# Hybrid decoder step: the L2 normalisation of q and k moved from the projection loop into the chunk pipeline of the gated DeltaNet

## The chip, the cores and the metric

The kernel runs on all 8 cores of one Trainium2 chip. Each core handles one prompt sequence and 16 of the 128 sample sequences, with the same program and no exchange between cores. The metric is the device time in microseconds (us) of the slowest core.

## The reference, cut to what matters

Two layers, each a token mixer followed by a gated ConvFFN. The mixer of layer 0 is a gated DeltaNet with 8 heads of size 128. The lines that bear on the change:

```python
qkv_c = jax.nn.silu(causal_dwconv(conv_prev, qkv, conv_w))      # width 4, per channel
q = l2norm(q) * (GDN_DK ** -0.5)          # l2norm(x) = x * rsqrt(sum(x*x, -1) + EPS), per token and head
k = l2norm(k)
# then, in chunks of 64 tokens (8 for the sample sequences), with decay G and beta:
kk = k @ k.T ; lower = strict(beta * kk * decay) ; T = inv(I + lower)
U = T @ (v * beta) ; W = T @ (k * beta * exp(G)) ; A = (q @ k.T) * decay
# scan over the chunks:
v_new = U - W @ S ; o = (q * exp(G)) @ S + A @ v_new ; S = S * exp(G_last) + k_dec.T @ v_new
```

The mixer of layer 1 is a causal pooling mixer. Both are untouched by the change except for the norm of q and k.

## The kernel before, in words

`SUPER` cuts a core's tokens into three super tiles: 592 prompt tokens and the 128 sample tokens; 704 prompt tokens; 768 prompt tokens. `run_super` takes each through the DeltaNet (`gdn`), the FFN, the pooling mixer, the second FFN and the final norm. Activations lie transposed, channels on partitions and tokens on the free axis. Prompt segments are cut into two tiles (296, 352 or 384 tokens in the three super tiles); the sample segment is one tile of 128.

**Projection loop** of `gdn`: eight units `u` of four 128-channel groups `fc`. Units 0 and 1 make q, 2 and 3 make k, 4 and 5 make v, 6 and 7 make the gate z. For each group and token tile TensorE (PE) runs 8 matmuls into a PSUM bank, ACT copies the bank to the buffer `ex`, GpSimd (POOL) copies a halo of three columns into it first, VectorE (DVE) runs the four-tap convolution (one TENSOR_SCALAR at L341, three SCALAR_TENSOR_TENSOR at L346), and ACT applies SiLU one tile later (`tail`) and writes bf16 into `QKVZ`. Eight PSUM banks rotate, so PE can run up to eight tiles ahead. The weights of unit `u` are in slot `u % 3`; `ld_win(u + 2)` is issued on POOL's queue at the start of unit `u`.

At the end of each of the units 0 to 3, still inside the loop over `u`, stands the norm: `nstage1` squares a tile of `QKVZ` (DVE) and multiplies it by a 128x128 matrix of ones (PE), `nstage2` takes Ln and Exp of the result (ACT) and multiplies the tile in place (DVE). That is 12 tiles a unit in the first super tile and 8 in the others, 112 in all, with at most two tiles in flight.

**Chunk stage** of `gdn`, behind a barrier: the jobs are one chunk of 16 tokens and 9 of 64, then 16 sample chunks of 8 tokens (super tile 1), 11 chunks of 64 (super tile 2) and 12 of 64 (super tile 3). `chunk_A` prepares a chunk, independently of the others: decays, k k', the triangular inverse by repeated squaring, W. `chunk_B` applies the state S, one chunk after the other. Both are generators; what lies between two `yield`s is a stage. The order of the program is made by the `while nextB < N` loop, a round at a time: one stage of the current `chunk_B`, then one stage of each of up to three running `chunk_A`s (`NA = 3`). At most four chunks may be between the start of A and the end of B. `chunk_A` takes 17 calls for a chunk of 64 tokens (16 `yield`s and the end) and 14 for one of 8; `chunk_B` takes 6. Each engine runs its instructions in this order.

```
while nextB < N:
    ... start chunk_A in free slots, if nextA < nextB + NC_
    ... one next() of actB
    ... one next() of every chunk_A in actA
```

After another barrier the output projection follows.

Synchronisation is by one semaphore per engine and one per DMA stream. `Prog.emit` writes a `wait_ge` for each dependency whose value is higher than any this queue has waited for. A DMA that overwrites a weight slot depends on every matmul that read it, so it is preceded by up to one wait for each of them: 96 in the first super tile (12 tiles x 8), 64 in the others.

Every operation is issued through helpers, so its line is the helper's: L321 and L323 matmul, L326 transpose, L334 ACT, L337 tensor_tensor, L341 tensor_scalar, L346 scalar_tensor_tensor, L352 copies, L355 DMA. `pb` is PSUM and `arena` the working memory in SBUF.

Of the kernel before, what the change touches and what calls it, by code (L numbers as in the profile page):

```python
# [6 lines left out]
F32 = mybir.dt.float32  # L7
BF16 = mybir.dt.bfloat16
ALU = mybir.AluOpType
AF = mybir.ActivationFunctionType  # L10
# [8 lines left out]
EPS = 1e-6  # L19
# [226 lines left out]
class Builder:  # L246
# [257 lines left out]
    def gdn(self, st):  # L504
# [4 lines left out]
        QKVZ, _ = self.A([128, 32, NT], BF16)  # L509
# [9 lines left out]
        sqh = [self.A([128, 512], BF16) for _ in range(3)]  # L519
        rin = [self.A([128, 512], F32) for _ in range(2)]  # L520
# [16 lines left out]
        for tile in st.tiles():  # L537
            seg, t0, n = tile
            c0 = seg.off + t0
# [16 lines left out]
        qk_list = []  # L556
        for u in range(8):
            wt, twt = wsl[u % 3]
            if u + 2 < 8:
                ld_win(u + 2)  # L560
            for j in range(4):
                fc = u * 4 + j
                kind = fc // 8
                prev_ext = None
                for tile in st.tiles():
                    seg, t0, n = tile
                    c0 = seg.off + t0
                    pb, tpb = self.bank()
                    for kc in range(8):
                        self.mm(pb[:, 0:n], wt[:, kc, j * 128:(j + 1) * 128], xn[:, kc, c0:c0 + n], [twt, xnt(kc, tile)[1]], [tpb],  # L570
                                start=(kc == 0), stop=(kc == 7))
                    dst = QKVZ[:, fc, c0:c0 + n]
                    tdst = self.tok("qkvz", self.phase_id, fc, c0)
                    if kind == 3:
                        self.act(self.V(seg, dst), self.V(seg, pb[:, 0:n]), AF.Silu, [tpb], [tdst])
                        continue
                    ex, tex = ext[self.rr("ext", [0, 1, 2])]
                    if seg.kind == "S":
                        self.cp("pool", self.ext_halo(seg, ex, 3), SHG[:, fc, :].rearrange("p (s r) -> p s r", r=3), [tSHG], [tex])
                    elif t0 == 0:  # L580
                        self.cp("pool", ex[:, 0:3], self.HG[:, fc, :], [self.tok("HG")], [tex])
                    else:
                        pe_, tpe_, pn = prev_ext
                        self.cp("pool", ex[:, 0:3], pe_[:, pn:pn + 3], [tpe_], [tex])
                    self.cp("act", self.ext_dst(seg, ex, 3, n), self.V(seg, pb[:, 0:n]), [tpb], [tex])
                    prev_ext = (ex, tex, n)
                    if seg.kind == "S":
                        self.cp("pool", SHG[:, fc, :].rearrange("p (s r) -> p s r", r=3), self.ext_tail(seg, ex, 3, n), [tex], [tSHG])
                    elif t0 + n == seg.n:
                        self.cp("pool", self.HG[:, fc, :], ex[:, n:n + 3], [tex], [self.tok("HG")])  # L590
                    ac, tac = acc[self.rr("acc", [0, 1])]
                    av = self.V(seg, ac[:, 0:n])
                    self.ts("dve", av, self.ext_tap(seg, ex, 3, 0, n), self.vcol("gcw", 0 * 24 + fc), ALU.mult, [tex, self.tC], [tac])
                    for tap in (1, 2, 3):
                        self.stt(av, self.ext_tap(seg, ex, 3, tap, n), self.vcol("gcw", tap * 24 + fc), av, ALU.mult, ALU.add, [tex, tac, self.tC], [tac])

                    def tail(dst=dst, tdst=tdst, ac=ac, tac=tac, n=n):
                        self.act(dst, ac[:, 0:n], AF.Silu, [tac], [tdst])
                    if pend:
                        pend.pop(0)()  # L600
                    pend.append(tail)
                    if kind < 2:
                        qk_list.append((kind, dst, tdst, n))
            while pend:
                pend.pop(0)()
            def nstage1(item):
                kind, dst, tdst, n = item
                sh, tsh = sqh[self.rr("sqh", [0, 1, 2])]
                self.tt("dve", sh[:, 0:n], dst, dst, ALU.mult, [tdst], [tsh])
                pb2, tpb2 = self.bank()  # L610
                self.mm(pb2[:, 0:n], self.ones_1[:], sh[:, 0:n], [tsh, self.tC], [tpb2])
                return pb2, tpb2

            def nstage2(item, pb2, tpb2):
                kind, dst, tdst, n = item
                ri, tri_ = rin[self.rr("rin", [0, 1])]
                self.act(ri[:, 0:n], pb2[:, 0:n], AF.Ln, [tpb2], [tri_], bias=EPS)
                self.act(ri[:, 0:n], ri[:, 0:n], AF.Exp, [tri_], [tri_], scale=-0.5, bias=(self.lnq[:, 0:1] if kind == 0 else None))
                self.tt("dve", dst, dst, ri[:, 0:n], ALU.mult, [tdst, tri_], [tdst])
            inflight = []  # L620
            for item in qk_list:
                inflight.append((item,) + nstage1(item))
                if len(inflight) > 2:
                    nstage2(*inflight.pop(0))
            while inflight:
                nstage2(*inflight.pop(0))
            qk_list = []
        if hasS:
            for fc in range(24):
# [70 lines left out]
        for tile in st.tiles():  # L700
            seg, t0, n = tile
            c0 = seg.off + t0
# [7 lines left out]
    def alloc_chunk_bufs(self, which):  # L710
        b = {}
        def a(name, shape, dt):
            b[name] = self.A(shape, dt)
        if which == "A":
            a("gbt", [64, 40], F32)
            for nm in ("Gt", "eG", "nbG", "nb", "dGl", "eGl"):
                a(nm, [64, 8], F32)
            a("Dm", [64, 512], F32); a("Du", [64, 512], F32); a("Dl", [64, 512], F32); a("eGbc", [128, 512], F32)
            b["rhsG"] = b["Dl"]
            a("Lneg", [64, 512], BF16); a("M0", [64, 512], BF16)  # L720
            a("QTa", [64, 512], BF16); a("QTb", [64, 512], BF16)
            a("kbgn", [64, 1024], BF16)
        elif which == "C":
            a("PQa", [64, 1024], BF16); a("PQb", [64, 1024], BF16); a("At", [64, 512], BF16)
            a("kd", [64, 1024], BF16); a("vb", [64, 1024], BF16)
            a("nWT", [128, 512], BF16); a("qdT", [128, 512], BF16); a("gtc", [128, 8], F32)
        else:
            a("vn", [64, 1024], BF16); a("sqo", [64, 1024], BF16); a("on", [64, 1024], BF16)
            a("Stmp", [128, 1024], F32); a("ss", [64, 8], F32); a("rs", [64, 8], F32)
        return b  # L730
# [10 lines left out]
    def chunk_A(self, job, QKVZ, GB, tGB, TA, CA):  # L741
        kind, c0, L, sidx = job
        B = dict(TA); B.update(CA)
        tC = self.tC
        Q = lambda h: QKVZ[:, h, c0:c0 + L]
        K = lambda h: QKVZ[:, 8 + h, c0:c0 + L]
        Vv = lambda h: QKVZ[:, 16 + h, c0:c0 + L]
        h3 = lambda ap: ap.rearrange("p (h l) -> p h l", l=L)
        hd = lambda ap: ap.rearrange("p (h d) -> p h d", d=128)
        W8 = 8 * L  # L750
        pg, tpg, ipg = self.bacq()
        self.tr(pg[0:L, 0:40], GB[0:40, c0:c0 + L], self.idf[0:40, 0:40], [tGB, tC], [tpg])
        gbt, tgbt = B["gbt"]
# [6 lines left out]
        rhsG, trG = B["rhsG"]  # L760
        self.tt("pool", h3(rhsG[0:L, 0:W8]), tri.unsqueeze(1).to_broadcast([L, 8, L]), g_tm.unsqueeze(2).to_broadcast([L, 8, L]),
                ALU.mult, [tgbt, tC], [trG])
# [8 lines left out]
        pG, tpG, ipG = self.bacq()  # L771
        self.mm(pG[:, 0:W8], self.ones_f[0:L, :], rhsG[0:L, 0:W8], [trG, tC], [tpG])
        self.act(eG[0:L, :], Gt[0:L, :], AF.Exp, [tGt], [teG])
# [3 lines left out]
        Dm, tDm = B["Dm"]; Du, tDu = B["Du"]; Dl, tDl = B["Dl"]; eGbc, teGbc = B["eGbc"]  # L777
# [6 lines left out]
        pk, tpk, ipk = self.bacq()  # L784
        pkb = pk[:].bitcast(BF16)
        for h in range(8):
            self.tr(pkb[0:L, h * 128:(h + 1) * 128], K(h), self.idb[:], [tC], [tpk])
        pv, tpv, ipv = self.bacq()
        pvb = pv[:].bitcast(BF16)
        for h in range(8):  # L790
# [15 lines left out]
        self.act(Dl[0:L, 0:W8], Dl[0:L, 0:W8], AF.Exp, [tDl], [tDl], scale=-1.0)  # L806
        pkk, tpkk, ipkk = self.bacq()
        for h in range(8):
            self.mm(pkk[0:L, h * L:(h + 1) * L], K(h), K(h), [], [tpkk])
        pkq, tpkq, ipkq = self.bacq()  # L810
        for h in range(8):
            self.mm(pkq[0:L, h * L:(h + 1) * L], K(h), Q(h), [], [tpkq])
        qdT, tqd = B["qdT"]
        self.tt("pool", h3(qdT[:, 0:W8]), QKVZ[:, 0:8, c0:c0 + L], h3(eGbc[:, 0:W8]), ALU.mult, [teGbc], [tqd])
        yield
        self.tt("pool", h3(Dl[0:L, 0:W8]), h3(Dl[0:L, 0:W8]), nb[0:L, :].unsqueeze(2).to_broadcast([L, 8, L]), ALU.mult,
                [tDl, tnb], [tDl])
# [36 lines left out]
        for k in range(1, nlev):  # L854
# [10 lines left out]
            for half in range(2):  # L865
                pp, tpp, ipp = self.bacq()
                for hh in range(4):
                    h = half * 4 + hh
# [459 lines left out]
```

How the kernel before makes its waits and increments, by code:

```python
            def run(e, engobj):  # L127
                seen = {}
                for o in prog.ops[e]:
                    for d in o.deps:
                        if d.is_dma:
                            key, val, sem = ("d", d.dma_sem), d.dma_val, dsem[d.dma_sem]
                        else:
                            key, val, sem = ("e", d.eng), d.ms, esem[d.eng]
                        if seen.get(key, 0) >= val:
                            continue
                        seen[key] = val
                        engobj.wait_ge(sem, val)
                    ins = o.fn(engobj)
                    if DEBUG_MAP is not None:
                        try:
                            DEBUG_MAP[str(ins.ins.name)] = o.where
                        except Exception as ex:
                            DEBUG_MAP["err"] = repr(ex)
                    if o.is_dma:
                        ins.then_inc(dsem[o.dma_sem], 16)
                    elif o.ms:
                        ins.then_inc(esem[e], 1)
                if e == "sp":
                    for k, st in prog.streams.items():
                        engobj.wait_ge(dsem[k], 16 * st[1])
```

## Time and profile before

| | us |
|---|---|
| time, median of 2 runs | 4060.79 (4059.79 to 4061.79) |
| the profiled execution's own time | 4081.27 |
| its span (core 7, the slowest) | 4079.0 |
| spans of all cores | 4020.2 to 4079.0 |

| engine | busy us | share of the span |
|---|---|---|
| PE matmul | 2669.3 | 65% |
| DVE | 2238.8 | 55% |
| ACT | 1622.7 | 40% |
| POOL | 1127.5 | 28% |

The profile is that of one execution on core 7. No engine is near full over the whole span, because the stages have different limits: each has to be read by its own window. Times of the rows are microseconds from the start of the span.

### The profile page before, as it was taken

The numbers are of one execution on the slowest core, as the hardware profiler recorded it, in microseconds if no ns is written. First come the engines' busy times: TensorE is split into PE (matmuls) and PEld (weight loads), VectorE is DVE, ScalarE is ACT, GpSimd is POOL, SyncE is SP. The second block draws the span as 40 slices with busy tenths as digits, with TensorE's granted clock in tenths as the row PEclk, the third lists the DMA queues.
The fourth block names the chain that finished last, engine by engine and source line by source line (L and its number), as shares of the span: only waits on it lengthen the run. The fifth ranks groups of instructions, "written<-read, shape, count | busy, mean of one in ns | idle before, by whom it ended". The sixth has DMA issues, their size and how long they took to land.

```text
span 4079.0 us, 73943 instructions; the slowest of 8 cores (4020.2 to 4079.0 us)
## 1 busy us (share of the span) xinstructions
PE 2669.3 (65%) x19333; PEld 1751.9 (43%) x19333; DVE 2238.8 (55%) x4514; ACT 1622.7 (40%) x3808; POOL 1127.5 (28%) x2107
## 2 busy tenths in 40 slices
PE   4467876657764777348775882884457875883776
PEld 2245655435442545225663551453225663441434
DVE  3665666536634662376663744741675763743672
ACT  3544433325602561254441631631544442630561
POOL 1113322213224331112331325321113331324331
PEclk9565555567765767666555775876776556986888
DMA  3210002244443444320003661671320003561654
GB/s 71 32 22 12 2 22 63 73 64 54 60 51 48 53 57 59 71 40 12 1 1 47 74 72 17 82 79 59 53 32 2 2 2 57 73 63 12 77 60 67
DMA packets 351548, 183.68 MB, mean 45 GB/s; under 512 B 143036, under 2 KB 346044, under 8 KB 350907
## 3 DMA queue, kind: packets, MB, share of 16 engines
q0 software_dynamic: 310656, 137.10, 27.8%
q1 hardware_dynamic: 40482, 41.87, 3.5%
q8 instruction: 166, 2.72, 0.3%
q14 instruction: 244, 2.00, 0.2%
HBM read 295.00 MB, written 21.03 MB: 77 GB/s over the span
## 4 chain that ended last, share of the span: by engine, by line
PE 49%; issue 13%; DVE 13%; ACT 11%; POOL 6%; DMA 5%; DVEq 1%; POOLq 1%; ACTq 0%; SPq 0%
PE pb L323 38%; ACT arena L334 10%; DVE arena L346 6%; PE pb L326 6%; PE pb L321 5%; POOL arena L337 5%; DVE arena L337 4%; DMA arena<-xp 2%; DVE arena L341 1%; DMA arena<-w_out 1%; POOL arena L352 1%; DMA arena<-w_up 1%; DMA arena<-w_in 1%; DVE arena L951 1%; ACT L334 1%
## 5 line engine op out<-in xcount | busy, mean ns | idle before, releaser
L323 PE MATMUL pb<-arena 128*128 128x352 bf16 (+12 forms) x14880 | 1977.6, 302 | 624.2 <-ACT arena L334 351.9
L323 PEld LDWEIGHTS pb<-arena 128*128 128x128 bf16 (+7 forms) x14880 | 1319.0, 118 | 1300.4 <-issue 798.9
L334 ACT ACTIVATE arena<-pb 128x296 f32<-128x296 f32 (+16 forms) x1986 | 821.3, 425 | 1107.0 <-POOL arena L352 311.9
L346 DVE SCALAR_TENSOR_TENSOR arena<-arena,vecs_sb 128x296 f32<-128x296 f32 (+3 forms) x1736 | 918.7, 543 | 357.6 <-ACT arena L334 237.5
L337 DVE TENSOR_TENSOR arena<-pb,arena 64x256 bf16<-64x256 f32 (+13 forms) x863 | 467.8, 571 | 184.9 <-PE pb L323 83.1
L334 ACT ACTIVATE arena<-arena 128x296 f32<-128x296 f32 (+13 forms) x891 | 364.6, 418 | 352.1 <-DVE arena L346 204.0
L334 ACT ACTIVATE arena<-pb,vecs_sb 128x296 f32<-128x296 f32 (+3 forms) x616 | 378.6, 615 | 23.5 <-DVE arena L337 21.5
L334 ACT ACTIVATE arena<-xT 128x296 bf16<-128x296 f32 (+3 forms) x140 | 64.6, 461 | 707.6 <-POOL arena L337 640.6
L337 DVE TENSOR_TENSOR arena<-arena 128x296 bf16<-128x296 f32 (+10 forms) x589 | 258.6, 455 | 98.2 <-ACT arena L334 93.9
L352 POOL COPY arena<-arena 128x2 f32<-128x2 f32 (+4 forms) x576 | 173.6, 302 | 498.6 <-ACT arena L334 345.0
L337 DVE TENSOR_TENSOR xT<-pb,xT 128x296 f32<-128x296 f32 (+3 forms) x168 | 81.4, 484 | 412.2 <-PE pb L323 412.2
L346 DVE SCALAR_TENSOR_TENSOR arena<-xT,vecs_sb,arena 128x296 bf16<-128x296 f32 (+7 forms) x280 | 156.0, 613 | 262.6 <-ACT arena L334 257.5
L326 PE MATMUL pb<-cst,arena 128*128 128x128 f32 (+13 forms) x609 | 133.7, 358 | 171.1 <-DMA arena<-xp 69.0
L323 PE MATMUL pb<-arena,ones_m 128*128 128x296 bf16 (+3 forms) x280 | 78.6, 460 | 249.0 <-ACT arena L334 239.2
L337 POOL TENSOR_TENSOR arena<-arena 128x512 bf16<-128x512 bf16 (+15 forms) x194 | 213.1, 1108 | 68.1 <-ACT arena L334 54.5
L337 POOL TENSOR_TENSOR arena<-xT 128x296 bf16<-128x296 f32 (+3 forms) x140 | 102.4, 737 | 392.2 <-ACT arena L334 204.0
L323 PE MATMUL pb<-arena,ones 128*128 128x296 bf16 (+3 forms) x112 | 43.1, 425 | 240.2 <-DVE arena L337 192.1
L326 PEld LDWEIGHTS pb<-cst,arena 128*128 128x128 f32 (+13 forms) x609 | 88.5, 180 | 216.6 <-issue 211.9
L326 PE MATMUL pb<-idb,arena 128*64 128x128 bf16 (+7 forms) x1568 | 136.8, 258 | 42.8 <-DVE arena L337 41.9
L352 POOL COPY HF<-arena 128x2 f32<-128x2 f32 x264 | 62.8, 238 | 362.8 <-ACT arena L334 362.8
L323 PEld LDWEIGHTS pb<-arena,ones_m 128*128 128x128 bf16 x280 | 34.7, 137 | 289.0 <-issue 274.5
L355 POOL DMA_DIRECT2D arena<-w_up x132 | 115.8, 883 | 147.8 <-PE pb L323 79.4
(64 smaller groups left out, 1743.1 us busy)
## 6 DMA issues: line engine op xcount, KB each, us to landing
arena<-w_up POOLq DMA_DIRECT2D x132, 512.0 KB, 8.1
arena<-w_down POOLq DMA_DIRECT2D x48, 704.0 KB, 7.9
arena<-w_in POOLq DMA_DIRECT2D x24, 1024.0 KB, 9.7
arena<-st_rec SPq DMA_DIRECT2D x16, 512.0 KB, 5.0
o_srec<-arena SPq DMA_DIRECT2D x16, 512.0 KB, 3.5
yp<-arena SPq DMA_DIRECT2D x14, 512.0 KB, 2.7
arena<-xp SPq DMA_DIRECT2D x13, 512.0 KB
arena<-w_out POOLq DMA_DIRECT2D x6, 1024.0 KB, 8.3
```

Of the source, the lines that this page charges most:

```text
L321: self.P.op("pe", lambda e: e.matmul(out, lhsT=lhsT, rhs=rhs, start=start, stop=stop, skip_group_check=True), r, w)
L323: self.P.op("pe", lambda e: e.matmul(out, lhsT=lhsT, rhs=rhs, start=start, stop=stop), r, w)
L326: self.P.op("pe", lambda e: e.transpose(out=out, in_=in_, identity=ident), r, w)
L334: self.P.op("act", lambda e: e.activation(out=out, in_=in_, func=func, **kw), r, w)
L337: self.P.op(eng, lambda e: e.tensor_tensor(out=out, in0=in0, in1=in1, op=op), r, w)
L341: self.P.op(eng, lambda e: e.tensor_scalar(out=out, in0=in0, scalar1=s1, scalar2=None, op0=op0), r, w)
L346: self.P.op("dve", lambda e: e.scalar_tensor_tensor(out=out, in0=in0, scalar=scalar, in1=in1, op0=op0, op1=op1), r, w)
L352: self.P.op(eng, lambda e: e.tensor_copy(out=out, in_=in_), r, w)
L355: self.P.op(q, lambda e: e.dma_start(out=out, in_=in_), r, w, stream=stream)
L951: self.P.op("dve", lambda e, o=ss[0:L, :], i=hd(sqo[0:L, :]): e.tensor_reduce(out=o, in_=i, axis=AX.X, op=ALU.add), [tsq], [tss])
```

## The change

The norm at the end of the units 0 to 3 is taken out of the projection loop, so that `QKVZ` holds q and k without it. `chunk_A` gets three stages in front, which compute it for the chunk's own 8 x L columns of q and of k (L is the chunk's length; 512 columns for 64 tokens). The squares and the results of Ln and Exp use the buffers `Dl`, `Dm` and `Du` of the slot, which grow from 64 to 128 partitions. A token `tqk` orders the readers of k and q in `chunk_A` after the norm.

```diff
@@ gdn, inside the loop over u
             while pend:
                 pend.pop(0)()
-            def nstage1(item):
-                kind, dst, tdst, n = item
-                sh, tsh = sqh[self.rr("sqh", [0, 1, 2])]
-                self.tt("dve", sh[:, 0:n], dst, dst, ALU.mult, [tdst], [tsh])
-                pb2, tpb2 = self.bank()
-                self.mm(pb2[:, 0:n], self.ones_1[:], sh[:, 0:n], [tsh, self.tC], [tpb2])
-                return pb2, tpb2
-
-            def nstage2(item, pb2, tpb2):
-                kind, dst, tdst, n = item
-                ri, tri_ = rin[self.rr("rin", [0, 1])]
-                self.act(ri[:, 0:n], pb2[:, 0:n], AF.Ln, [tpb2], [tri_], bias=EPS)
-                self.act(ri[:, 0:n], ri[:, 0:n], AF.Exp, [tri_], [tri_], scale=-0.5, bias=(self.lnq[:, 0:1] if kind == 0 else None))
-                self.tt("dve", dst, dst, ri[:, 0:n], ALU.mult, [tdst, tri_], [tdst])
-            inflight = []
-            for item in qk_list:
-                inflight.append((item,) + nstage1(item))
-                if len(inflight) > 2:
-                    nstage2(*inflight.pop(0))
-            while inflight:
-                nstage2(*inflight.pop(0))
             qk_list = []
@@ alloc_chunk_bufs
-            a("Dm", [64, 512], F32); a("Du", [64, 512], F32); a("Dl", [64, 512], F32); a("eGbc", [128, 512], F32)
+            a("Dm", [128, 512], F32); a("Du", [128, 512], F32); a("Dl", [128, 512], F32); a("eGbc", [128, 512], F32)
@@ chunk_A
+        tqk = self.tok("qkn", self.phase_id, c0)
+        Q3 = QKVZ[:, 0:8, c0:c0 + L]
+        K3 = QKVZ[:, 8:16, c0:c0 + L]
+        Dm, tDm = B["Dm"]; Du, tDu = B["Du"]; Dl, tDl = B["Dl"]
+        sqv = Dl.bitcast(BF16)
+        sqk, sqq = sqv[:, 0:W8], sqv[:, 512:512 + W8]
+        self.tt("dve", h3(sqk), K3, K3, ALU.mult, [], [tDl])
+        self.tt("dve", h3(sqq), Q3, Q3, ALU.mult, [], [tDl])
+        yield
+        pn, tpn, ipn = self.bacq()
+        self.mm(pn[:, 0:W8], self.ones_1[:], sqk, [tDl, tC], [tpn])
+        self.act(Dm[:, 0:W8], pn[:, 0:W8], AF.Ln, [tpn], [tDm], bias=EPS)
+        self.brel(ipn)
+        pn2, tpn2, ipn2 = self.bacq()
+        self.mm(pn2[:, 0:W8], self.ones_1[:], sqq, [tDl, tC], [tpn2])
+        self.act(Du[:, 0:W8], pn2[:, 0:W8], AF.Ln, [tpn2], [tDu], bias=EPS)
+        self.brel(ipn2)
+        yield
+        self.act(Dm[:, 0:W8], Dm[:, 0:W8], AF.Exp, [tDm], [tDm], scale=-0.5)
+        self.act(Du[:, 0:W8], Du[:, 0:W8], AF.Exp, [tDu], [tDu], scale=-0.5, bias=self.lnq[:, 0:1])
+        self.tt("dve", K3, K3, h3(Dm[:, 0:W8]), ALU.mult, [tDm], [tqk])
+        self.tt("dve", Q3, Q3, h3(Du[:, 0:W8]), ALU.mult, [tDu], [tqk])
+        yield
         pg, tpg, ipg = self.bacq()
...
-            self.tr(pkb[0:L, h * 128:(h + 1) * 128], K(h), self.idb[:], [tC], [tpk])
+            self.tr(pkb[0:L, h * 128:(h + 1) * 128], K(h), self.idb[:], [tC, tqk], [tpk])
...
-            self.mm(pkk[0:L, h * L:(h + 1) * L], K(h), K(h), [], [tpkk])
+            self.mm(pkk[0:L, h * L:(h + 1) * L], K(h), K(h), [tqk], [tpkk])
...
-            self.mm(pkq[0:L, h * L:(h + 1) * L], K(h), Q(h), [], [tpkq])
+            self.mm(pkq[0:L, h * L:(h + 1) * L], K(h), Q(h), [tqk], [tpkq])
...
-        self.tt("pool", h3(qdT[:, 0:W8]), QKVZ[:, 0:8, c0:c0 + L], h3(eGbc[:, 0:W8]), ALU.mult, [teGbc], [tqd])
+        self.tt("pool", h3(qdT[:, 0:W8]), QKVZ[:, 0:8, c0:c0 + L], h3(eGbc[:, 0:W8]), ALU.mult, [teGbc, tqk], [tqd])
```

## Rows read from the trace of the kernel before

**Rows 1.** Page, part 1: busy us (share of the span) xinstructions.

```profile
PE 2669.3 (65%) x19333; PEld 1751.9 (43%) x19333; DVE 2238.8 (55%) x4514; ACT 1622.7 (40%) x3808; POOL 1127.5 (28%) x2107
```

**Rows 2.** Windows of core 7, super tile 2: units 0-3, units 4-5, chunk stage.

```profile
core 7: us, PE busy (x) PEld busy (x) DVE busy (x) ACT busy (x) POOL busy (x), PEclk, DMA share, GB/s
...
1709.90:1835.80 125.90, 49.25 (x236) 25.25 (x237) 91.67 (x193) 67.57 (x136) 15.33 (x51) 0.66 0.22 34
1835.80:1876.70 40.90, 34.62 (x182) 19.33 (x180) 33.34 (x64) 14.37 (x31) 7.25 (x24) 0.79 0.17 27
...
1892.90:2167.60 274.70, 208.78 (x2076) 164.38 (x2076) 178.66 (x319) 129.10 (x298) 94.99 (x77) 0.51 0.01 1
```

**Rows 3.** Timeline, DVE, unit 0 to 1 of super tile 1 (start, duration, idle before).

```profile
112.62 1.26 DVE L346 SCALAR_TENSOR_TENSOR arena<-arena,vecs_sb 128x128 f32<-128x128 f32 x3
113.80 0.67 DVE L337 TENSOR_TENSOR arena<-arena 128x296 bf16<-128x296 bf16 x3
...
128.22 0.38 DVE L341 TENSOR_SCALAR arena<-arena,vecs_sb 128x296 f32<-128x296 f32 x1 [0.72 <-ACT arena L334]
```

**Rows 4.** Timeline, DVE: first instruction of units 0, 4, 5, three super tiles.

```profile
90.08 0.35 DVE L341 TENSOR_SCALAR arena<-arena,vecs_sb 128x296 f32<-128x296 f32 x1
...
241.72 0.37 DVE L341 TENSOR_SCALAR arena<-arena,vecs_sb 128x296 f32<-128x296 f32 x1 [0.76 <-ACT arena L334]
...
270.99 0.38 DVE L341 TENSOR_SCALAR arena<-arena,vecs_sb 128x296 f32<-128x296 f32 x1 [5.49 <-ACT arena L334]
...
1709.91 0.38 DVE L341 TENSOR_SCALAR arena<-arena,vecs_sb 128x352 f32<-128x352 f32 x1
...
1835.83 0.40 DVE L341 TENSOR_SCALAR arena<-arena,vecs_sb 128x352 f32<-128x352 f32 x1 [1.13 <-ACT arena L334]
...
1857.54 0.40 DVE L341 TENSOR_SCALAR arena<-arena,vecs_sb 128x352 f32<-128x352 f32 x1 [2.50 <-ACT arena L334]
...
2882.64 0.40 DVE L341 TENSOR_SCALAR arena<-arena,vecs_sb 128x384 f32<-128x384 f32 x1
...
3013.62 0.42 DVE L341 TENSOR_SCALAR arena<-arena,vecs_sb 128x384 f32<-128x384 f32 x1 [1.29 <-ACT arena L334]
...
3036.69 0.42 DVE L341 TENSOR_SCALAR arena<-arena,vecs_sb 128x384 f32<-128x384 f32 x1 [2.92 <-ACT arena L334]
```

**Rows 5.** Timeline, POOL: weight load issued at the start of unit 5.

```profile
269.31 0.87 POOL L355 DMA_DIRECT2D arena<-w_in  x1 [6.42 <-issue]
...
1855.81 0.87 POOL L355 DMA_DIRECT2D arena<-w_in  x1 [4.22 <-PE pb L323]
```

**Rows 6.** Windows: one 64-token chunk, one sample chunk (columns as Rows 2).

```profile
2042.30:2065.70 23.40, 19.24 (x192) 15.15 (x192) 16.45 (x30) 11.60 (x27) 8.67 (x7) 0.50 0.01 1
...
689.20:705.00 15.80, 10.48 (x147) 7.95 (x143) 9.88 (x23) 5.03 (x18) 4.48 (x9) 0.50 0.24 68
```

**Rows 7.** Waits, 400 to 540 us: us in total, times, longest.

```profile
PE pb L323 <- DVE arena L352: 13.8, 6, 2.5
...
PE pb L323 <- ACT arena L334: 10.6, 6, 1.8
...
PE pb L323 <- DVE arena L337: 2.6, 6, 1.6
```

**Rows 8.** Prices of the norm's instructions: page part 5; groups; DVE timeline.

```profile
L323 PE MATMUL pb<-arena,ones 128*128 128x296 bf16 (+3 forms) x112 | 43.1, 425 | 240.2 <-DVE arena L337 192.1
...
L334 ACT ACTIVATE arena<-pb 128x384 f32<-128x384 f32 x80 | 38.1, 477 | 13.8 <-PE pb L323 11.0 <-POOL arena L352 2.8
...
L334 ACT ACTIVATE arena<-arena,lnq 128x384 f32<-128x384 f32 x16 | 9.8, 615 | 1.5
...
2902.64 0.89 DVE L337 TENSOR_TENSOR arena<-arena 128x384 bf16<-128x384 bf16 x3
...
2911.89 0.56 DVE L337 TENSOR_TENSOR arena<-arena 128x384 bf16<-128x384 bf16 x1 [0.25 <-ACT arena L334]
```

**Rows 9.** Timeline of the chunk stage: POOL and DVE side by side.

```profile
2061.87 1.14 POOL L337 TENSOR_TENSOR arena<-arena,idb 64x512 bf16<-64x512 bf16 x1 [7.24 <-ACT arena L334]
2061.93 1.10 DVE L337 TENSOR_TENSOR arena<-arena 64x8 f32<-64x8 f32 x1 [0.43 <-ACT arena L334]
...
2081.95 0.15 DVE L341 TENSOR_SCALAR arena<-arena 64x8 f32<-64x8 f32 x1
```

## The prediction

> **What bounds the kernel now.** I read the page first. No engine is above 65% over the span [rows 1], so there is no one bound, and the two stages that the change touches have to be read by windows. In [rows 2] they differ. In units 0 to 3 of the projection PE is busy for 49.25 of 125.90 us and DVE for 91.67; in units 4 and 5, which have the same convolution and no norm, DVE is busy for 33.34 of 40.90. In the chunk stage PE is busy for 208.78 of 274.70 us at a granted clock of 0.51, DVE for 178.66. So the projection is paced by DVE and the chunk stage mostly by PE, at the lower of its clock levels (1.2 GHz).
>
> Next the timeline of DVE at the end of a unit. The last convolution of unit 0 begins at 112.62; from 113.80 the norm runs, and the first convolution of unit 1 begins only at 128.22 [rows 3]. The queues are in order: PE's matmuls of unit 1 stand behind the matmuls with ones, which wait for DVE's squares, and those wait for DVE's own earlier multiplications, which wait for ACT. The norm therefore empties the pipeline at the end of each of four units, in three super tiles.
>
> The chunk stage repeats exactly: 23.40 us for a 64-token chunk with PE busy for 19.24, DVE for 16.45, ACT for 11.60 and POOL for 8.67 [rows 6]. PE's missing 4.2 us are hops: it waits for DVE and ACT to take a result out of PSUM, (13.8 + 10.6 + 2.6) / 6 = 4.5 us a chunk [rows 7]. One B takes 6 rounds and one A 17 in three slots, 5.7 a chunk, so B's six rounds set the order, at 23.4 / 6 = 3.9 us a round.
>
> **What the change removes.** The kernel has a model of a q or k unit without its norm: unit 4. The first instructions of units 0, 4 and 5 [rows 4] give, for the three super tiles,
> - 1: four units with the norm 241.72 - 90.08 = 151.64; four without 4 x (270.99 - 241.72) = 117.08; difference 34.6
> - 2: 1835.83 - 1709.91 = 125.92; 4 x (1857.54 - 1835.83) = 86.84; difference 39.1
> - 3: 3013.62 - 2882.64 = 130.98; 4 x (3036.69 - 3013.62) = 92.28; difference 38.7
>
> Together **112.4 us off the path**. The table loads between SiLU and Ln lie inside these intervals and are no term of their own. The pause is not removed whole: DVE still stands idle for 5.49 us before unit 5 of super tile 1 and for 2.50 and 2.92 in the others [rows 4]. What is late there is POOL: before the load of the next weights its queue stands for 6.42 and 4.22 us [rows 5], which is 0.067 us for each of the 96 and 64 `wait_ge` that stand before it, and the halo copy is behind that DMA. Today this runs beside the norm; afterwards it shows at four more boundaries in each super tile. The difference above has it in already. PE has room: 64 matmuls of 384 columns at 1.2 GHz are 64 x 0.32 = 20.5 us in a unit of 23.07.
>
> **What it adds.** For a 64-token chunk, four DVE instructions, four on ACT and two on PE, of 512 columns. Three squares of 384 columns take 0.89 us and a multiplication 0.56 [rows 8]; in proportion 0.40 and 0.75, so 2.3 us for two of each on DVE. ACT: 0.477 and 0.615 for 384 columns [rows 8]; I take 0.6 for 512 columns of Ln and 0.65 as the mean of the two Exp, 2.5 us in all. PE: 425 ns in the mean of 313 columns, 0.70 in proportion; 512 / 1.2 GHz is 0.43; I take 0.5, 1.0 us for two. No DMA is added. The two matmuls wait for squares of the round before. The multiplications wait for ACT's Exp in the same stage, and behind them on DVE stand the evacuations of the slots that follow in the round; for those PE waits.
>
> _Steady chunks._ Below, the cost is PE's streaming alone, 0.9 us a chunk, if DVE's 7 idle us and ACT's 11.8 take the rest. Above, it is everything end to end: 2.3 + 2.5 + 1.0 = 5.8 us. Between them I go by rounds: A now takes 20 calls, 20 / 3 = 6.67 rounds a chunk, so A's slots set the order instead of B. The work in a round hardly changes (PE 20.2 / 6.67 = 3.0 us against 3.2; DVE 18.7 / 6.67 = 2.8 against 2.7), so a round should still take 3.9 us: 26.0 us a chunk, **+2.6**. It is nearer the lower end because PE is the busiest engine and gets least. There are 24 such intervals (7, 8 and 9; I leave out the first and the last, which are short), so 24 x 2.6 = 62.4 us.
>
> _Filling._ Behind each barrier three slots start together, with nothing beside them. ACT is the longest: 3 x 2.5 = 7.6 us, with 0.9 for the first square and matmul and 0.7 for the last multiplication 9.2 us, twice; in super tile 1, where one of the three chunks has 16 tokens, 7.8. Together 26.2 us; at least 18, if the decays' first stages run beside it, at most 33.
>
> _Sample chunks._ 15.80 us with PE at 10.48 and DVE at 9.88 [rows 6]. A takes 17 calls instead of 14, 5.67 rounds, still under B's 6, so the order stays. The ten instructions have 64 columns, some 0.2 us each. Nothing at best; 2.0 at most; I take 0.8, x 16 = 12.8 us.
>
> **Sum.** -112.4 + 62.4 + 26.2 + 12.8 = **-11 us**. The sum stands against the profiled execution, 4081.3 us (span 4079.0 and 2.3 around it): 4070. That execution is 20.5 us above the median of the runs, so in those terms 4050 us. Two per cent, about what a measurement of this kernel can tell from no change, is 81 us.
>
> **A rule against the change.** A DVE instruction on 64x8 elements with both inputs in SBUF took 1.10 us and ended with the POOL instruction beside it, which began 0.06 us earlier and took 1.14; a tensor_scalar of the same size took 0.15 [rows 9]. All four new DVE instructions have two inputs in SBUF, while nearly all of DVE's present work in the chunk stage reads PSUM. POOL is busy for 37% of a chunk [rows 6]. The Trainium skill (SBUF — State Buffer, section Who interferes with whom) says that a DVE instruction with two SBUF inputs and a GpSimd one that reads SBUF exclude each other, the later one blocked until the first ends; by that rule the trace agrees. It gives a rival of its own, next.
>
> **Rivals.**
> - _DVE held up by POOL (slower)._ Each of the four meets a POOL instruction with a chance of 0.37 and then waits for about half of its mean 1.24 us or more: some 0.25 us each, 1 us a chunk, and POOL waits in turn for up to 2.3 us. Place: the third new stage, where DVE already waits for ACT and PE waits for DVE behind it. It decides when DVE's additions stop fitting in its 7 idle us, that is when they and ACT's lie on the path. Price at the upper end: 24 x 5.8 + 33 + 32 = 204 us against 112, so +92 and 4150 us. For it: the rows on the lock, and hops that PE already waits on. Against it: DVE has 30% left. The change costs more than it gives from (112.4 - 39) / 24 = 3.1 us a chunk; it is slower by over 2% only from (193 - 39) / 24 = 6.4 on with those other terms, or from (193 - 65) / 24 = 5.4 with the dear ones.
> - _Nearly all hidden (faster)._ The new stages fill the gaps of PE's hops: 24 x 0.9 + 18 + 3 = 43 us against 112, so -69 and about 3991. For it: no engine is full, and POOL's waits do not matter today. Against it: PE at 82% has the least room, and the extra rounds come with hops of their own. Beyond 2% it goes only if a chunk stays at 23.4 us and the rest costs under 31.
> - _The gain of the projection does not come._ Units 0 to 3 might become bound by PE, if the granted clock stays at 1.2 GHz and PE loses the head start that the norm gave it. Against it: unit 4 and 5 ran at 0.79 [rows 2] and one after the other without norm. Price: half of the 112, so +45, 4107 us.
>
> **Chances.** Forecast (a chunk at 24.9 to 27.2 us, 4010 to 4080) 0.5; hidden 0.25; DVE held up 0.2; projection 0.05. Both signs have weight, since the two large terms nearly cancel: the range runs to near the hidden case and into the held-up one, 3990 to 4105. Faster by over 2% is the outer part of the hidden case, 0.06; slower by over 2% the outer part of the two slower ones, 0.06; within 2% 0.88.
>
> **What would show it.** In the profile after: units 0 to 3 with the period of unit 4 (29.3, 21.7 and 23.1 us), with 5.5, 2.5 and 2.9 us of DVE idle before each behind the weight load on POOL; no table load between SiLU and Ln inside the units; in the chunk stage intervals of about 26 us in place of 23.4, alternating, since 20 rounds for three chunks have no common step with six; sample chunks at 16.6; the first chunk of a super tile done about 9 us later after the barrier; some of the squares and multiplications stretched until a POOL instruction ends. I am wrong if a chunk stays under 24.5 or goes beyond 27.5 us, or if the units keep a pause of more than 8 us.

## The result: 3.9% slower, and the profile after

The changed kernel takes 4214.17 us in the median, against 4062.37 of the kernel before on the same chips; the ratio is 1.0389, with a 95% interval of 1.0357 to 1.0421. I had forecast 4050, with a range of 3990 to 4105. Ratios leave out the clearly longer executions, in which the cores of one die show a lower granted clock; over the cores of an undisturbed die the mean span is 4026 us before and 4176 after. The projection gave what was forecast; the chunk stage cost 2.6 times what was forecast for it.

The profiled execution (core 3, span 4229.0 us) first. Page, part 1, answers to [rows 1]:

```profile
PE 2680.9 (63%) x19319; PEld 1732.3 (41%) x19319; DVE 2326.0 (55%) x4486; ACT 1570.3 (37%) x3756; POOL 1139.2 (27%) x2107
```

PE has nearly the same work (2669.3 us before) in a longer span, so what was added is waiting. Timeline of DVE, first instructions of the units 0 and 4, super tiles 1, 2 and 3, answering to [rows 4]:

```profile
89.22 0.35 DVE L341 TENSOR_SCALAR arena<-arena,vecs_sb 128x296 f32<-128x296 f32 x1
...
206.52 0.38 DVE L341 TENSOR_SCALAR arena<-arena,vecs_sb 128x296 f32<-128x296 f32 x1 [5.49 <-ACT arena L334]
...
1751.66 0.38 DVE L341 TENSOR_SCALAR arena<-arena,vecs_sb 128x352 f32<-128x352 f32 x1
...
1839.88 0.40 DVE L341 TENSOR_SCALAR arena<-arena,vecs_sb 128x352 f32<-128x352 f32 x1 [2.79 <-ACT arena L334]
...
2962.29 0.40 DVE L341 TENSOR_SCALAR arena<-arena,vecs_sb 128x384 f32<-128x384 f32 x1
...
3053.92 0.42 DVE L341 TENSOR_SCALAR arena<-arena,vecs_sb 128x384 f32<-128x384 f32 x1 [2.63 <-ACT arena L334]
```

The four units take 117.3, 88.2 and 91.6 us in place of 151.6, 125.9 and 131.0: 111.4 us gained, and the pauses behind POOL's waits stand where they were expected.

Timeline of DVE in the chunk stage of super tile 2: the last instruction of `chunk_B`, once per chunk. The distance from one to the next is called the interval of a chunk below.

```profile
2059.05 0.73 DVE L346 SCALAR_TENSOR_TENSOR arena<-pb,vecs_sb,arena 128x512 bf16<-128x512 bf16 x1
...
2091.21 0.73 DVE L346 SCALAR_TENSOR_TENSOR arena<-pb,vecs_sb,arena 128x512 bf16<-128x512 bf16 x1
...
2120.53 0.73 DVE L346 SCALAR_TENSOR_TENSOR arena<-pb,vecs_sb,arena 128x512 bf16<-128x512 bf16 x1
...
2153.80 0.73 DVE L346 SCALAR_TENSOR_TENSOR arena<-pb,vecs_sb,arena 128x512 bf16<-128x512 bf16 x1
```

Intervals of 32.2, 29.3 and 33.3 us, 31.6 in the mean, where 23.4 stood and 26.0 was forecast. They are a surer measure than the whole time: in every kernel, the mean of six of them in super tile 2 is the same on all eight cores within 0.15 us. Windows of these three chunks and of one sample chunk answer to [rows 6]:

```profile
2059.10:2153.80 94.70, 62.18 (x573) 46.26 (x573) 61.70 (x101) 41.27 (x93) 26.78 (x21) 0.50 0.00 1
...
702.10:720.00 17.90, 10.99 (x143) 8.22 (x143) 12.71 (x27) 5.40 (x22) 4.47 (x9) 0.50 0.22 60
```

Per chunk PE is busy for 20.7 of 31.6 us: 10.8 idle, where it was 4.2. DVE 20.6, ACT 13.8. No engine is a bound. The waits in the same stretch (us in total, times, longest), beside [rows 7]:

```profile
PE pb L323 <- ACT arena L334: 18.2, 10, 4.2
...
PE pb L326 <- DVE arena L337: 9.7, 3, 4.1
...
PE pb L323 <- DVE arena L337: 2.4, 4, 0.8
PE pb L323 <- DVE arena L352: 1.2, 2, 0.9
```

Over three chunks that is 32.4 us with the smaller lines, 10.8 a chunk. The first line is the largest and grew the most: 6.1 us a chunk for ACT, where it was 1.8 [rows 7]; 1.4 of it stands before the new matmuls with ones. The second line is new: once per chunk PE's transposes wait 3.2 us for DVE. Groups of PE in the stretch say which ones they are; the tiles of 64x128 are the output `on` of `chunk_B`:

```profile
L323 PE MATMUL pb<-arena,ones 128*128 128x512 bf16 x6 | 3.6, 593 | 4.1 <-ACT arena L334 4.1
...
L326 PE MATMUL pb<-idb,arena 64*128 64x64 bf16 x24 | 1.7, 234 | 9.7 <-DVE arena L337 9.7
```

And the new instructions themselves. Filling of super tile 2, with POOL idle, then the squares in the steady state with POOL beside them:

```profile
1894.88 2.69 DVE L337 TENSOR_TENSOR arena<-arena 128x512 bf16<-128x512 bf16 x6 [13.55 <-ACT arena L334]
1902.24 4.29 DVE L337 TENSOR_TENSOR arena<-arena 128x512 bf16<-128x512 bf16 x6 [4.67 <-ACT arena L334]
...
2099.99 3.04 DVE L337 TENSOR_TENSOR arena<-arena 128x512 bf16<-128x512 bf16 x2
...
2100.14 2.60 POOL L337 TENSOR_TENSOR arena<-arena,cst 64x512 f32<-64x512 f32 x2 [4.58 <-DVE arena L337]
```

Undisturbed, a square takes 2.69 / 6 = 0.45 and a multiplication 4.29 / 6 = 0.72 us. Two squares beside POOL took 3.04, until 0.3 us after POOL's two instructions were through.

From first to last, the three chunk stages grew by 98.7, 80.0 and 84.3 us, 263 in all: filling 42 (12.2, 15.5, 14.0 until the first chunk is through), 64-token chunks 197, sample chunks 24, each counted until its last chunk is through. Less the projection's 111, that is the 152 us measured.

### The profile page after: what moved, and what is told of

It reads as the page before. It is cut to its first block, busy times and chain, and to the rows that moved or that the text cites. A ratio compares the mean times of both kernels' runs of the same rounds, so it can differ in the third digit from the quotient of the medians.

```text
span 4229.0 us, 73570 instructions; the slowest of 8 cores (4162.3 to 4229.0 us)
## 1 busy us (share of the span) xinstructions
PE 2680.9 (63%) x19319; PEld 1732.3 (41%) x19319; DVE 2326.0 (55%) x4486; ACT 1570.3 (37%) x3756; POOL 1139.2 (27%) x2107
## 4 chain that ended last, share of the span: by engine, by line
PE 45%; DVE 15%; issue 15%; ACT 11%; POOL 6%; DMA 5%; POOLq 1%; DVEq 1%; ACTq 0%; SPq 0%
PE pb L323 35%; ACT arena L334 11%; DVE arena L346 6%; PE pb L326 5%; DVE arena L337 5%; PE pb L321 5%; POOL arena L337 5%; DMA arena<-xp 2%; DVE arena L341 1%; DVE arena L953 1%; DMA arena<-w_out 1%; POOL arena L352 1%; DMA arena<-w_up 1%; POOLq L138 1%; DVEq L138 1%
## 5 line engine op out<-in xcount | busy, mean ns | idle before, releaser
L323 PE MATMUL pb<-arena 128*128 128x352 bf16 (+14 forms) x14880 | 1986.7, 300 | 778.5 <-ACT arena L334 529.8
L323 PEld LDWEIGHTS pb<-arena 128*128 128x128 bf16 (+7 forms) x14880 | 1297.8, 117 | 1476.8 <-issue 990.2
L334 ACT ACTIVATE arena<-pb 64x256 bf16<-64x256 f32 (+18 forms) x1972 | 809.7, 427 | 1243.9 <-POOL arena L352 348.5
L334 ACT ACTIVATE arena<-arena 128x296 f32<-128x296 f32 (+14 forms) x884 | 359.7, 419 | 407.8 <-DVE arena L346 242.0
L337 DVE TENSOR_TENSOR arena<-arena 128x512 bf16<-128x512 bf16 (+9 forms) x561 | 298.5, 535 | 83.6 <-ACT arena L334 61.1
L352 POOL COPY arena<-arena 128x2 f32<-128x2 f32 (+4 forms) x576 | 182.7, 318 | 378.6 <-ACT arena L334 252.4
L326 PE MATMUL pb<-idb,arena 128*64 128x128 bf16 (+8 forms) x1568 | 138.6, 258 | 202.2 <-DVE arena L337 154.5
L326 PEld LDWEIGHTS pb<-idb,arena 128*64 128x64 bf16 (+8 forms) x1568 | 118.3, 135 | 218.2 <-issue 216.1
```

The lines of the kernel that those rows point to most:

```text
L323: self.P.op("pe", lambda e: e.matmul(out, lhsT=lhsT, rhs=rhs, start=start, stop=stop), r, w)
L326: self.P.op("pe", lambda e: e.transpose(out=out, in_=in_, identity=ident), r, w)
L334: self.P.op("act", lambda e: e.activation(out=out, in_=in_, func=func, **kw), r, w)
L337: self.P.op(eng, lambda e: e.tensor_tensor(out=out, in0=in0, in1=in1, op=op), r, w)
L352: self.P.op(eng, lambda e: e.tensor_copy(out=out, in_=in_), r, w)
```

## The experiments

Theories. **Order**: the 20 calls instead of 17 change which stages share a round, and how many rounds a chunk takes; an in-order queue pays for that whatever the stages hold. **Work**: the ten instructions and their waits. **Lock**: of the work, what DVE and POOL cost each other. A ratio is to the kernel before, measured beside it. The last table gives the intervals of all kernels.

**Three empty stages.**

```diff
 # kernel before, chunk_A
+        yield
+        yield
+        yield
         pg, tpg, ipg = self.bacq()
```

> The kernel before with three empty stages (three more yields and no instruction) in front of chunk_A: the same work, only the order in the queues changes. Theory O (order: 20 calls instead of 17 push B's rhythm from 6 rounds a chunk to 6.67 and spoil an order in which the slots' stages happened to fit): most of the 8 us that a 64-token chunk gained in the changed kernel (23.4 to about 31.6) is here already, so 27 to 30 us a chunk, sample chunks unchanged at 15.8, 4150 to 4230 us in all. Theory W (work: the ten new instructions and their waits in the queues): the rounds merely carry less work each, a chunk stays at 23.4 to 24.5 us, 4060 to 4090 us.

4200.3 us, 1.0325 (1.0230 to 1.0420); the four executions spread from 4150.21 to 4207.16, so the intervals tell more. Timeline of DVE, the same instruction:

```profile
2033.03 0.73 DVE L346 SCALAR_TENSOR_TENSOR arena<-pb,vecs_sb,arena 128x512 bf16<-128x512 bf16 x1
2062.49 0.73 DVE L346 SCALAR_TENSOR_TENSOR arena<-pb,vecs_sb,arena 128x512 bf16<-128x512 bf16 x1
2089.43 0.73 DVE L346 SCALAR_TENSOR_TENSOR arena<-pb,vecs_sb,arena 128x512 bf16<-128x512 bf16 x1
2113.90 0.73 DVE L346 SCALAR_TENSOR_TENSOR arena<-pb,vecs_sb,arena 128x512 bf16<-128x512 bf16 x1
```

29.5, 26.9 and 24.5 us, 26.9 in the mean, the same rhythm of long and short as in the changed kernel, with not one instruction added. Worked through, the loop starts the chunks of B 6, 6 and 8 rounds apart once `chunk_A` takes 20 calls, and the 8 falls on the longest interval. What PE waits for in these three chunks:

```profile
PE pb L323 <- ACT arena L334: 13.6, 7, 3.0
PE pb L323 <- DVE arena L337: 6.1, 3, 3.3
PE pb L326 <- DVE arena L337: 1.8, 3, 1.2
```

So 4.5 us a chunk for ACT and 0.6 for the transposes are there already, without the norm's instructions. Order costs 3.5 us a chunk by itself, and 1.4 a sample chunk, where I had expected none. It is not "most of the 8": work has its own share.

**The same work, no extra calls.** Squares beside the first old stage, matmuls and Ln beside the second, Exp and multiplications beside the third; the squares go to `kbgn`, which is free until then.

```diff
 # changed kernel: the three stages in front go, their instructions come behind
 # those of the old stages 1, 2 and 3
+        sqv, tsqv = B["kbgn"]
+        ... squares
         yield
...
+        ... matmuls with ones, Ln
         yield
...
+        ... Exp, multiplications
         yield
```

> The changed kernel with the same norm instructions, but issued beside the first three old stages of chunk_A instead of in three stages in front (the squares in the buffer kbgn), so that chunk_A takes 17 calls again. Theory O: a 64-token chunk falls back to 24.5 to 26.5 us, and with the 112 us gained in the projection the kernel comes to 3990 to 4050 us. Theory W: the same instructions cost the same, about 31 us a chunk, 4190 to 4230 us.

4051.8 us, 0.9986 (0.9947 to 1.0025), 27.3 us a chunk. So nearly the whole 3.9% goes with the place of the same ten instructions. The chunk is above the 24.5 to 26.5 that theory order gave: beside the old stages, work costs 3.9.

**No norm at all.** The kernel before with the norm of q and k left out; SiLU of q and k has a scale of 0.05 to keep the recurrence bounded.

```diff
-            ... nstage1, nstage2 and their loop
-                        self.act(dst, ac[:, 0:n], AF.Silu, [tac], [tdst])
+                        self.act(dst, ac[:, 0:n], AF.Silu, [tac], [tdst], scale=sc)
```

> The kernel before with the norm of q and k left out altogether (SiLU of q and k gets a scale of 0.05 so that the recurrence stays bounded): what the removal alone gives. Both theories: units 0 to 3 take 29.3, 21.7 and 23.1 us as in the changed kernel, the chunk stages stay as they were at 23.4 and 15.8 us, in all 112 us less than before, 3940 to 3960 us. If the changed clock or the lost head start of PE cost something elsewhere, less is gained.

3948.18 us, 0.9726 (0.9650 to 0.9801): by the ratio 111 us of 4051.5, with an interval from 81 to 142. The trace is sharper: the four units take 117.3, 86.6 and 91.2 us, 113 less than before. Chunks at 23.4 and 15.8 us. The first term of the sum stands.

**No new DVE instruction with two SBUF inputs.** In the changed kernel, ACT makes the squares and Exp writes to PSUM; the lines for k are shown, those for q are alike.

```diff
-        self.tt("dve", h3(sqk), K3, K3, ALU.mult, [], [tDl])
+        self.act(h3(sqk), K3, AF.Square, [], [tDl])
...
-        self.act(Dm[:, 0:W8], Dm[:, 0:W8], AF.Exp, [tDm], [tDm], scale=-0.5)
-        self.tt("dve", K3, K3, h3(Dm[:, 0:W8]), ALU.mult, [tDm], [tqk])
+        self.act(px[:, 0:W8], Dm[:, 0:W8], AF.Exp, [tDm], [tpx], scale=-0.5)      # px: PSUM
+        self.tt("dve", K3, K3, h3(px[:, 0:W8]), ALU.mult, [tpx], [tqk])
```

> The changed kernel with no new DVE instruction of two SBUF inputs: the squares are made by ACT, and Exp writes to PSUM, so that the multiplications read one operand there. ACT gets 1.2 us more a chunk, DVE 0.8 less. Theory L (DVE and POOL hold each other up): a 64-token chunk falls from about 31.6 to 28 to 29.5 us, 4130 to 4170 us. Theory O: nothing much changes, 31 to 32 us a chunk, 4200 to 4235 us.

4156.83 us, 1.0252 (1.0163 to 1.0341), 30.0 us a chunk: 1.6 less, the slow end of what theory lock gave. It helps and does not explain the loss.

**One empty stage in front.** As the first, with one `yield`.

> The kernel before with one empty stage in front of chunk_A: 18 calls, which still fit three slots and four chunks in six rounds of B, but every stage of A now runs one round later against B. Theory R (rate: what costs is that A's slots set more than six rounds a chunk): a 64-token chunk stays at 23.4 us and the total within 15 us of the kernel before. Theory P (phase: what costs is which stages share a round): some other figure, 24 to 26 us a chunk, 20 to 70 us more in all; then the 15.8 us of a sample chunk move as well.

24.3 us a chunk and 16.5 a sample chunk. The profiled execution took 4073.42 us, with a mean span of its cores of 4062 us against the 4026 before; it is the fastest of five by 43 us (median 4130.92), there is no ratio, and the intervals carry the verdict. Still six rounds a chunk, still no work: phase alone, that is which stages share a round, costs 0.9 and 0.7 us.

**Three empty stages at the end.**

```diff
         CA["Tt"] = (Ttv, tTt)
         yield
+        yield
+        yield
+        yield
```

> The kernel before with three empty stages at the end of chunk_A: 20 calls as with three in front. Theory R: the same 26.9 us a 64-token chunk as there. Sample chunks: B sets six rounds in both, so theory R has 15.8 us, as before the change; theory P has 15.8 too, since A's stages keep their place against the start of the chunk, or 17.2 as with three in front if any shift does it. In all 4120 to 4160 us.

4077.34 us, 1.0070 (1.0033 to 1.0107). 28.8, 21.8 and 23.2 us, 24.6 in the mean, and 15.8 a sample chunk. So 20 calls cost 1.2 us without a shift in front, and the shift of A's stages against B's the other 2.3 of the 3.5. The 1.2 is not the number of rounds alone: with 20 calls the pairing of A's stages with B's also changes from chunk to chunk, and these two were not told apart. In the sample chunks, where the number does not matter, all 1.4 is shift. Theory R alone is refuted, and my estimate of 26.9 with it.

**Both remedies**, place and engines: the norm beside the old stages, squares by ACT and Exp to PSUM.

> Both remedies together: the norm beside the first three old stages (17 calls), squares by ACT and Exp to PSUM. If the waits on POOL are what the work costs beyond its length, a 64-token chunk falls from 27.3 to 25.3 to 26 us and the total to 3990 to 4020 us; if ACT, which gets 1.2 us more a chunk, takes their place, it stays at 27 us and 4050 us.

4020.67 us, 0.9932 (0.9895 to 0.9970), 25.9 us a chunk: the first expectation for the chunk, its total missed by less than 1 us.

**Exp one stage earlier.**

```diff
         self.act(Dm[:, 0:W8], px[:, 0:W8], AF.Ln, [tpx], [tDm], bias=EPS)
...
+        self.act(px[:, 0:W8], Dm[:, 0:W8], AF.Exp, [tDm], [tpx], scale=-0.5)
         yield
...
         yield
...
-        self.act(px[:, 0:W8], Dm[:, 0:W8], AF.Exp, [tDm], [tpx], scale=-0.5)
         self.tt("dve", K3, K3, h3(px[:, 0:W8]), ALU.mult, [tpx], [tqk])
```

> As the run before this, but Exp is issued one stage earlier, right behind Ln, so that DVE's multiplications no longer wait for ACT in the same round; their two PSUM banks are held over one stage. If hops inside a round are what costs, another 0.5 to 1.5 us a 64-token chunk, 3970 to 4000 us; if only the length of the work counts, the same as that run within 10 us.

4060.94 us, 1.0032 (0.9990 to 1.0075), 26.9 us: slower by 1.0 a chunk than the run before. One hop less inside a round, and four ACT instructions in a row where two stood. Both expectations missed. Which instruction is late behind them I did not trace.

**Squares on POOL**, the rest as both remedies.

> The norm beside the first three old stages, Exp to PSUM, and the squares on POOL instead of ACT (which took 25.9 us a 64-token chunk in the run with both remedies). Two squares of 512 columns are about 2.3 us a chunk on an engine that is idle for 60% of it, and ACT gets 1.2 us back. If ACT's length mattered there: 25 to 25.5 us a chunk, 3995 to 4015 us. If the squares on POOL delay its other instructions (decays, S times its factor) or meet DVE: 26 to 27 us, 4020 to 4050 us.

4016.44 us, 0.9940 (0.9905 to 0.9975), 25.9 us: no difference that can be told. Either ACT's 1.2 us were slack there, or the squares cost as much on POOL; this run alone does not say which.

**Only Exp to PSUM**, in the changed kernel.

> The changed kernel with Exp to PSUM alone, the squares left on DVE: it splits the 1.7 us a 64-token chunk that both changes gave together (31.6 to 29.9). If the multiplications were the ones that met POOL, nearly all of it is here, 29.9 to 30.3 us, 4150 to 4165 us; if the squares did, 31 us and 4190 us or more.

4190.46 us, 1.0353 (1.0295 to 1.0411), 31.4 us. So 0.2 of the 1.6 us belongs to the multiplications and 1.4 to the squares, which take 2.2 us a chunk in this kernel (6.7 us for 6 in three chunks), against 0.9 undisturbed. Taking the squares off DVE ends both their length and their wait; the two were not told apart.

**A tiny instruction beside POOL.** In the sample chunks with three empty stages, the 8x8 negation of beta on DVE is stretched by POOL's two instructions (timeline):

```profile
689.28 1.03 POOL L352 CAST arena<-arena 128x1024 bf16<-128x1024 f32 x1
...
689.72 2.47 DVE L341 TENSOR_SCALAR arena<-arena 8x8 f32<-8x8 f32 x1
...
690.28 1.89 POOL L337 TENSOR_TENSOR arena<-arena 128x1024 f32<-128x1024 f32 x1
```

It looked like the whole cost of the shift. The test was to do it on ACT:

```diff
-        self.ts("dve", nb[0:L, :], beta, -1.0, ALU.mult, [tgbt], [tnb])
+        self.act(nb[0:L, :], beta, AF.Copy, [tgbt], [tnb], scale=-1.0)
```

> The kernel before with three empty stages in front, and one tiny instruction moved: the negation of beta (8x8 or 64x8 elements, SBUF to SBUF) is done by ACT instead of DVE. With the empty stages in front it took 2.47 us on DVE in every sample chunk, beside POOL's instructions, against 0.15 before. Theory C (the new pairing of stages costs because it puts SBUF instructions of DVE beside POOL's): a sample chunk falls from 17.2 back to 15.8 to 16.3 us, a 64-token chunk from 26.9 by 0.3 to 1 us, 25 to 40 us less in all. Theory Q (the pairing costs through PE's and ACT's order; DVE's wait is slack): both stay within 0.2 us of 17.2 and 26.9.

4150.73 us, 1.0256 (1.0220 to 1.0292), inside the interval of the run with three empty stages; chunks 26.9 and 17.2, not moved. But part of the stretch only moved on. Groups of DVE in eight sample chunks (655 to 793 us), the product of beta with exp(G) that follows, with the negation on DVE and then on ACT:

```profile
L337 DVE TENSOR_TENSOR arena<-arena 8x8 f32<-8x8 f32 x8 | 1.2, 155 | 0.8
...
L337 DVE TENSOR_TENSOR arena<-arena 8x8 f32<-8x8 f32 x8 | 10.0, 1248 | 8.9 <-ACT arena L334 8.9
```

Negation and product together fell from 2.6 to 1.2 us a sample chunk, and in the 64-token chunks from 1.8 to 0.5, with both intervals where they were: that much was slack, and theory C is refuted for the 64-token chunks. In the sample chunks 1.2 us beside POOL were left, so there it is refuted only in part; the trace speaks against it too, since DVE stands idle for about 1 us behind the product, waiting for PE. What PE waits for in the same stretch:

```profile
PE pb L323 <- DVE arena L337: 20.6, 8, 2.6
```

2.6 us in every chunk. The order in the queue explains such a wait: two of A's evacuations of 1024 columns and B's reduction, 1.2 us each, stand on DVE right before the sum that PE waits for. That this is the cause was read, not tried. Nor is it the cost as it stands: with the smaller lines PE waits for 6.8 us a sample chunk here, and it waited for 5.4 before the change, 4.7 of them for ACT.

**The best version.** Both remedies, the negation on ACT and its product with exp(G) on POOL.

> The version with both remedies (25.9 us a 64-token chunk, 16.5 a sample chunk) with the negation of beta on ACT and its product with exp(G) (64x8, two SBUF inputs, 1.1 us beside POOL) on POOL itself. By theory C another 0.5 to 1 us a 64-token chunk and 0 to 0.7 a sample chunk: 3980 to 4005 us. By theory Q unchanged, 4012 to 4022 us.

4010.87 us, 0.9937 (0.9904 to 0.9970), 25.4 us a chunk: 0.5 less. Here, unlike in the run before, the stretched product is off DVE too (1.1 us a chunk with both remedies, in three chunks of super tile 2). The sample chunks did not move, and neither theory gave this total. In the whole time it can't be told from both remedies alone; against the kernel before it is 0.6% faster.

| kernel | calls | 64-token chunk, us | sample chunk, us |
|---|---|---|---|
| before; no norm | 17 | 23.4 | 15.8 |
| one empty stage in front | 18 | 24.3 | 16.5 |
| three empty at the end | 20 | 24.6 | 15.8 |
| three empty in front; the same with negation on ACT | 20 | 26.9 | 17.2 |
| changed | 20 | 31.6 | 17.6 |
| changed, Exp to PSUM | 20 | 31.4 | 17.6 |
| changed, no two SBUF inputs | 20 | 30.0 | 17.6 |
| beside | 17 | 27.3 | 16.5 |
| beside, Exp early | 17 | 26.9 | 17.0 |
| beside, remedies; with squares on POOL | 17 | 25.9 | 16.5 |
| best version | 17 | 25.4 | 16.5 |

## Why the prediction was wrong, step by step

- **What is removed: right.** 112.4 us forecast, 111.4 in the trace, 113 in that of the kernel without norm. A neighbouring unit of the same loop was the model for it, with the pause that POOL's waits leave.
- **Steady chunks: this step failed.** +2.6 us a chunk forecast, +8.2 measured. "The work in a round hardly changes, so a round should still take 3.9 us" took order and work as two readings of one cost, to be chosen between. They add: order 3.5 (20 calls 1.2, shift in front 2.3), work 3.9, together 7.4. That leaves 0.8 of the 8.2 that neither shows alone; the work was priced beside the old stages, and that it costs the same in stages of its own is an assumption. A round took 94.7 / 20 = 4.7 us in place of 3.9. For the empty stages alone 3.9 was nearly right, 80.9 / 20 = 4.0. The upper bound of 5.8 held the work end to end and nothing for the order, so it was no bound.
- **Why a round had been cheap.** The kernel before ran a period of exactly six rounds, in which each stage of A always met the same stage of B, and PE was idle for only 4.2 of 23.4 us. I read "repeats exactly" off the trace and did not ask what the repetition was worth. One empty stage already cost 0.9 us.
- **Sample chunks: failed the same way.** "So the order stays" confused the number of rounds, which did stay at six, with the pairing, which moved by three stages: 1.4 of the 1.8 us, where I had put 0.8 for everything.
- **Filling:** 26 forecast, 42 measured. In super tile 2, 11.6 us pass until the old first stage starts (rows above), more than my 9.2; the other 3.9 came later in the fill and were not split. With three empty stages in front the fill is as long as before (63.1 us in super tile 2), so all of it is work.
- **DVE held up by POOL:** seen rightly, and weighed rightly as not the whole. The four instructions take 3.9 us a chunk instead of 2.3, so 1.6 against my 1.0; moving the squares to ACT and Exp to PSUM gave back 1.4 to 1.6 in either order. The rival's direction came true, its mechanism only in part.
- **Rounds of 6.67:** right, with the intervals unequal as said.

## What to carry to other kernels

Where in-order queues are filled by a round-robin of generators, the calls per generator and their offset are a resource like time on an engine: an empty `yield` cost 0.9 us a chunk here, three cost 3.5. Put new work beside existing stages, and test an order with empty stages before moving work into it. When two effects can each explain a cost, price both and add them until something excludes one. And a stretched instruction is not yet a cost: take it away, and look whether the next one is stretched in its place.

## What the runs showed of the hardware that I had not expected

A DVE tensor_scalar with a single SBUF input waits for POOL too: 64x8 elements took 1.93 us beside a POOL instruction of 1.89, against 0.15 [rows 9] (changed kernel, timeline). The trace of the kernel before had it already: one of 64x8 took 2.25 us from 328.79 on, beside POOL instructions that ended at 331.02. So the contrast that the prediction drew from [rows 9] was one of moment and not of kind.

```profile
2092.54 1.93 DVE L341 TENSOR_SCALAR arena<-arena 64x8 f32<-64x8 f32 x1
...
2092.55 1.89 POOL L337 TENSOR_TENSOR arena<-S,arena 128x1024 f32<-128x1024 f32 x1
```

The Trainium skill (SBUF — State Buffer, section Who interferes with whom) says that tensor_scalar can enter a mode that takes both ports and then excludes GpSimd; the trace agrees, the DVE instruction ending 0.03 us behind POOL's. And, in the means of the three chunks above, Exp of 512 columns took 709 ns with a bias held in SBUF and 616 without; with Exp to PSUM, the multiplication took 687 ns with one operand there, little less than the 720 from SBUF alone.
